# Two transformer blocks on one core: the 64-byte gaps between high and low halves of the activations are taken out

## The diff under test

The two statements that move the cursor by 64 bytes are removed, one between `x_hi` and `x_lo`, one between `hid_hi` and `hid_lo`. `x_lo` and everything placed from `arena` on begins 64 bytes lower, `hid_lo` and everything behind it 128 bytes lower. The distance from `x_hi` to `x_lo` goes from 17,472 to 17,408 bytes, that from `hid_hi` to `hid_lo` from 45,120 to 45,056. No instruction is added, removed or reordered.

```diff
         x_res = place("x_res", [P, KT, N2])
         x_hi_at = cursor[0]
         x_hi = place("x_hi", [P, KT, N2], F32R)
-        cursor[0] += 64
         x_lo_at = cursor[0]
         x_lo = place("x_lo", [P, KT, N2], F32R)
         branch_f = place("branch_f", [P, KT, S], at=x_hi_at)
         xmeta = place("xmeta", [META, D], at=x_lo_at)
         arena = cursor[0]
         hid_hi = place("hid_hi", [P, FT, S], F32R)
-        cursor[0] += 64
         hid_lo = place("hid_lo", [P, FT, S], F32R)
         arena_end = cursor[0]
```

## What the kernel has to compute

```python
proj = h @ w_in[l]                                   # 2048 -> 5456
mixed = jnp.concatenate([diff_out, dsa_out], axis=-1) @ w_o[l]
x = x + gate_a[:, None] * rms_norm(mixed, g_attn_post[l])
h = rms_norm(x, g_ffn_pre[l]) * (1.0 + scale_f[:, None]) + shift_f[:, None]
ff = (jax.nn.silu(h @ w_gate[l]) * (h @ w_up[l])) @ w_down[l]    # 2048 -> 5632 -> 2048
x = x + gate_f[:, None] * rms_norm(ff, g_ffn_post[l])
...
proj = hn @ w_in[l]                                  # second block, 2048 -> 3904
h = h + mix @ w_out[l]
h = h + conv_glu(rmsnorm(h, ffn_norm_g[l]), w_gate[l], w_up[l], conv_w[l], conv_b[l], w_down[l])
```

## The kernel as it stood

| | before |
|---|---|
| time, median of 3 runs | 2591.0 us (2586.09 to 2592.0) |
| the profiled execution, its own time | 2586.09 us |
| its span | 2584.3 us |
| granted TensorE clock, mean of the span | 0.979 of full speed |
| TensorE matmul busy | 2479.3 us, 96% |
| TensorE weight load busy | 2348.3 us, 91% |
| VectorE busy | 1439.8 us, 56% |
| ScalarE busy | 1032.9 us, 40% |
| GpSimd busy | 290.8 us, 11% |
| DMA | 504.24 MB, mean 195 GB/s |

### One profiled run, no edit

How to read it: one execution, slowest core, us unless ns; L and a number is a source line. 1 busy time by engine, 2 the same in 40 slices (tenths; PEclk the granted TensorE clock), 3 DMA queues, 4 the chain that set the end, 5 groups by cost and what they waited for, 6 DMA issues and landing times.

```text
span 2584.3 us, 47889 instructions
## 1 busy us (share of the span) xinstructions
PE 2479.3 (96%) x20022; PEld 2348.3 (91%) x20022; DVE 1439.8 (56%) x1926; ACT 1032.9 (40%) x1332; POOL 290.8 (11%) x372
## 2 busy tenths in 40 slices
PE   6999988989999999999989998998999999999999
PEld 4999857979999999999979997878999999999999
DVE  3687657966764444443455554755655555554443
ACT  3533244344333434333334445443444444443333
POOL 5000122410100000011113002113000000000000
PEclk8999989989999999999989999999999999999999
DMA  9887865977785555555544442314455555555553
GB/s 345 290 289 267 292 211 173 334 274 244 249 291 192 186 187 184 184 180 181 189 135 150 148 153 66 115 66 131 148 179 188 181 182 178 179 182 181 190 181 130
DMA packets 263862, 504.24 MB, mean 195 GB/s; under 512 B 17152, under 2 KB 26283, under 8 KB 263467
## 3 DMA queue, kind: packets, MB, share of 16 engines
q1 hardware_dynamic: 257899, 494.97, 57.0%
q10 hardware_dynamic: 5840, 7.52, 0.9%
HBM read 498.04 MB, written 2.10 MB: 194 GB/s over the span
## 4 chain that ended last, share of the span: by engine, by line
PE 80%; DVE 8%; ACT 4%; issue 4%; DMA 2%; SPq 1%; POOL 1%; DVEq 0%; ACTq 0%; POOLq 0%
PE bank L2110 24%; PE bank L2112 24%; PE bank L2111 24%; ACT w_hi L935 3%; DVE w_lo L1458 3%; PE bank L2145 2%; DMA raw<-in_w_in 1%; DVE tmp L1592 1%; DVE ada_acc L1486 1%; DMA staged<-in_w_ada 1%; SPq L646 1%; PE bank L2254 1%; SPq L739 1%; PE bank L2455 0%; ACT x_hi L1046 0%
## 5 line engine op out<-in xcount | busy, mean ns | idle before, releaser
L1458 DVE TENSOR_TENSOR w_lo<-raw,w_hi 128x2048 fp32r<-128x2048 f32 (+3 forms) x386 | 863.5, 2237 | 942.2 <-ACT w_hi L935 941.7
L2110 PE MATMUL bank<-x_hi,w_hi 128*128 128x256 f32 (+2 forms) x4608 | 1317.5, 286 | 35.6 <-DVE w_lo L1458 19.1
L2112 PE MATMUL bank<-x_hi,w_lo 128*128 128x256 f32 (+2 forms) x4608 | 1307.6, 284 | 0.0
L2111 PE MATMUL bank<-x_lo,w_hi 128*128 128x256 f32 (+2 forms) x4608 | 1301.2, 282 | 0.0
L935 ACT ACTIVATE w_hi<-raw 128x2048 fp32r<-128x2048 f32 (+3 forms) x386 | 718.7, 1862 | 1032.8 <-PE bank L2112 905.8
L2110 PEld LDWEIGHTS bank<-x_hi,w_hi 128*128 128x128 f32 x4608 | 873.0, 189 | 71.9 <-issue 40.7
L2111 PEld LDWEIGHTS bank<-x_lo,w_hi 128*128 128x128 f32 x4608 | 873.1, 189 | 1.2 <-issue 1.2
L2112 PEld LDWEIGHTS bank<-x_hi,w_lo 128*128 128x128 f32 x4608 | 872.2, 189 | 0.0
L2112 PE MATMUL bank<-hid_hi,w_lo 128*128 128x256 f32 x1408 | 397.0, 282 | 0.0
L2110 PE MATMUL bank<-hid_hi,w_hi 128*128 128x256 f32 x1408 | 394.1, 280 | 2.8 <-DVE w_lo L1458 1.5
L2111 PE MATMUL bank<-hid_lo,w_hi 128*128 128x256 f32 x1408 | 394.3, 280 | 0.0
(11 more groups left out here) (332 smaller groups left out, 1462.6 us busy)
## 6 DMA issues: line engine op xcount, KB each, us to landing
raw<-in_w_gate SPq DMA_DIRECT2D x88, 1024.0 KB, 5.2
raw<-in_w_up SPq DMA_DIRECT2D x88, 1024.0 KB, 5.2
raw<-in_w_ada SPq DMA_DIRECT2D x72, 1024.0 KB, 6.7
raw<-in_w_in SPq DMA_DIRECT2D x68, 1024.0 KB, 5.7
raw<-in_w_down SPq DMA_DIRECT2D x64, 1024.0 KB, 5.0
raw<-in_w_down SPq DMA_DIRECT2D x32, 768.0 KB, 4.3
beside<-in_w_ada SPq DMA_DIRECT2D x16, 1024.0 KB, 7.5
raw<-in_w_o SPq DMA_DIRECT2D x16, 1024.0 KB, 6.7
```

Of the source, the lines that this page charges most:

```text
L1458: dve.tensor_tensor(w_lo[ps][:, 0:width], raw[slot][:, 0:width], w_hi[ps][:, 0:width], ALU.subtract).then_inc(raw_free[slot], 1)
L2110: pe.matmul(out, wh[:, k, c], hi(k0 + k), start=a0, stop=False)
L2111: pe.matmul(out, wh[:, k, c], lo(k0 + k), start=False, stop=False)
L2112: ins = pe.matmul(out, wl_[:, k, c], hi(k0 + k), start=False, stop=z)
```

## Timing with the edit

Slower: a run takes 0.53% more time than it did.

The changed kernel takes 2602.88 us (median of 5 runs, 2599.05 to 2606.17) against 2589.51 us before (5 runs, 2585.1 to 2592.0): the ratio is 1.0053, 95% interval 1.0038 to 1.0068, so it is slower by about 13 us. The profiled execution has a span of 2602.4 us, 18.1 us more than before. A ratio here is the recorded comparison and need not be the quotient of the two medians beside it.

What follows compares the result with a forecast made beforehand. The prediction took TensorE to bound the stretches where the moved tiles are used. With no instruction, byte or wait removed and no residue effect seen, its sum was 0 us on the path: 2,591 us expected, range 2,584 to 2,602.

Steps and rivals of the forecast that it cites:

- Nothing but the speed of single accesses could change: Whole kernel: the change removes no instruction, byte or wait and only moves tiles, so only single accesses could change speed.
- VectorE shows no collision of equal residues: VectorE subtractions: 1.12 ns a column with tiles whole multiples of 1,024 bytes apart; 426 ns for 258 columns 64 bytes off.
- TensorE's matmuls follow at 0.117 us: TensorE matmul starts: mean step 0.117 us for hid (1,024 bytes apart) and x (1,088), so address residue costs nothing.
- the sum of 0 us on the path: Whole kernel: the move adds or saves 0 us, so the time stays at the median before.
- The way in which it could end slower: TensorE matmuls with a low half: each starts 5 ns late, 30 us in all, about 2,621 us; slower had chance 0.24.

## Looking back

### Why the prediction was wrong

The prediction was no change, 2,591 us with a range of 2,584 to 2,602; the kernel takes 2602.9, slower by 0.53% (interval 0.38 to 0.68%).

**The main cause.** The change put the moving operands of both down projections (hid_hi and hid_lo) on the same address residue of 256 bytes as the weight tiles that TensorE loads between them. Each of their 4,224 matmuls then starts 120.0 ns after the one before instead of 117.8, some 9.3 us, of which 8.6 us show, as waits in these stages got 0.7 us shorter. Another 4.9 us come from the first MLP's gate and up products, where x_hi and x_lo lost the 64 bytes between them (118.3 ns for 117.1). The sum, 13.5 us, is about the difference of the medians (13.4 us, and by the interval of the ratio 10 to 18 us). The products with x ahead of the first MLP got slower too (118.2 ns for 117.3, an estimated 2.4 us); how much of that reaches the end isn't shown, as that stage's waits differ by more from trace to trace. That it is the distance from the weights in the down projections, and not the equal halves, is shown by four runs: with only the gap in hid removed both halves share a residue 64 bytes off the weights, and the stages stay at 117.78 ns (time ratio 0.9998); with every tile 64 bytes higher all distances are kept and they stay at 119.98; with the weight tiles moved by 64 bytes, or hid moved by 192, the halves still share a residue and the spacing falls to between 113.3 and 117.8 (ratio 0.9971 each). What the other engines do meanwhile isn't the cause: in the changed kernel's down projections the spacing is 120.0 ns where ScalarE, VectorE and GpSimd are all idle, too.

**Nothing but the speed of single accesses could change.** Right as far as seen. Instructions and bytes are the same, and in windows without a wait TensorE was busy throughout at a granted clock of 1.00 in both kernels, with 336 matmuls in 40 us where there had been 342.

**VectorE shows no collision of equal residues.** Right: the subtraction of 2,048 columns takes 2302 ns before and after, and that of 258 columns, whose two halves came to one residue, 426 and 425 ns. But it was no evidence on TensorE, whose spacing did change.

**TensorE's matmuls follow at 0.117 us whether the step between moving operands is 1,024 bytes or 64 bytes off that, so the residue doesn't show.** This is the step that failed, twice, and with it the sum of 0 us on the path. It read starts that are printed in steps of 10 ns over eight and sixteen matmuls, and mixed three kinds of step in one mean. The unrounded starts of the same trace, some 1,400 of each kind, have 118.3 ns from hid_hi to hid_lo, 115.1 from there back to hid_hi, and 120.0 from one k to the next, where the changed kernel has 120.0, 119.9 and 120.0: the address did show. And it compared moving operands with each other only. Both of hid's halves lay off the weights before, by 64 and 128 bytes, and the rows of x run through four residues with the halves 64 bytes apart, so no stretch that was looked at had both halves at the weights' residue, as the change was to put them. The Trainium skill's page "TensorE: Matmul & The Clock Gate" (Step-by-step: what each phase is for) says that loading the next tile's weights doesn't take read bandwidth from the running matmul, and its page "SBUF — State Buffer" (Who interferes with whom) that TensorE never waits on anyone. By these no address would matter; the 120.0 against 117.8 and 113.3 ns here differ with nothing but addresses changed, and the measurement decides.

**The way in which it could end slower: a low half that shares its high half's residue starts 5 ns late, 30 us in all.** It was given a chance of 0.24. The direction came true, the size was 13.4 us. For hid the mechanism was wrong (halves at one residue, 64 bytes above the weights, cost nothing). For x the condition fits what was seen: in all six kernels without 64 bytes between x_hi and x_lo the first MLP takes 515.3 to 516.4 us, in the two with it 510.9 and 511.5, whichever half was moved and wherever the weights were. That is 1.25 ns a matmul, not 5 ns for each low half. The distance from the weights counts for x too: the four rows of x that lie at the four distances in turn take 117.5 to 119.1 ns a matmul, and when the weights or x were moved these values moved on to the next row while the mean stayed.

**The gaps don't add up one by one.** With only the gap in hid gone the down projections lost nothing, with only the gap in x gone 3.0 us, with both 8.6. Taking out the gap in x also moves hid_hi onto the weights' residue, and the gap in hid then brings hid_lo there.

The second MLP shows next to nothing of the gap in x (514.5 and 514.7 us), where products of 258 and 256 columns alternate: its products of 256 columns got slower there too, 118.2 ns for 117.8, while those of 258 columns got faster, 119.8 for 119.95.

What stays open: why products of 258 columns gain by what those of 256 lose by. The kernel with all tiles 64 bytes up measured 0.70% slower, where its first MLP and down projections account for 12.7 us, 0.5%; its trace is of an execution of 2600.1 us, the shortest of four (median 2605.4), so the rest wasn't traced. That the weight load and the moving operand hinder each other inside TensorE is the reading that fits the runs; where in the memory it happens wasn't measured.

### What to carry to other kernels

Where matmuls follow one another without a wait, count them in equal windows, or average unrounded starts by kind of step, before calling an address harmless: 2 ns in 118 was 8.6 us here. When a tile in SBUF moves, look at its distance from every operand that the same engine reads meanwhile, the weight tiles above all, not only from its neighbour. An edit that moves one tile moves all that are placed behind it, so test each part alone and together.

### What the runs showed of the hardware

- The spacing of fp32r matmuls of 128 x 128 weights with 256 moving columns depends on the distance of the moving operand from the weight tiles modulo 256 bytes. With both hid halves at distance 0 it is 120.0 ns (288 cycles of 2.4 GHz) in all eight blocks of 512 output columns, at 64 bytes above 117.78 ns in all eight, at 128 bytes mostly 118.7, at 64 below 113.33 (272 cycles) or 117.78. All of them at a granted clock of 1.00. That it repeats with 256 bytes is seen in the first MLP, where rows of x 256 bytes apart within 1,024 take the same time within 0.6 ns.
- At some distances there are two steady speeds. A block of 528 matmuls takes one of them within its first 50 or so and nearly always keeps it to its end: with hid 64 bytes below the weights 113.33 or 117.78 ns, with hid_hi at the weights' residue and hid_lo 64 above 117.78 or 120.0. What decides between the two wasn't found.
- The mean length recorded for a matmul shows it weakly. These are the tile views of hid_lo (duration min/median/max ns, first and last start), before and after; the weight load went from 188 to 192 ns in the median and the matmul from 280 to 283:

```profile
L2111 PEld LDWEIGHTS bank<-hid_lo,w_hi x1408: 187/188/192, 1065.9 to 2578.8; 128*128 128x128 f32 x176
L2111 PE MATMUL bank<-hid_lo,w_hi x1408: 274/280/286, 1066.0 to 2578.9; 128*128 128x256 f32 x176
```

```profile
L2109 PEld LDWEIGHTS bank<-hid_lo,w_hi x1408: 187/192/193, 1076.3 to 2596.9; 128*128 128x128 f32 x176
L2109 PE MATMUL bank<-hid_lo,w_hi x1408: 277/283/283, 1076.4 to 2597.0; 128*128 128x256 f32 x176
```
